# Two transformer layers on one core: the down product's block products in another order, and four smaller moves around the norms

**Profile.** One profiled execution on the slowest core, in us unless ns is written; L12 is line 12 of the kernel. 1 busy time (PEld: TensorE's weight loads), 2 busy tenths in 40 slices (PEclk: granted clock), 3 DMA queues, 4 the chain that ended last, 5 costly groups with the idle time before them and its releaser, 6 DMA issues.

```text
span 3316.8 us, 49012 instructions
## 1 busy us (share of the span) xinstructions
PE 3130.9 (94%) x19954; PEld 2830.8 (85%) x19954; DVE 2140.4 (65%) x3443; ACT 1203.1 (36%) x1985; POOL 653.9 (20%) x450
## 2 busy tenths in 40 slices
PE   5999999999789999999989998999997999999998
PEld 4998766668689999999979986666696999999998
DVE  5894745555878878878766847455416544454986
ACT  3222445553342232233342324455525323223332
POOL 0001232212012222231010103222220222231400
PEclk7997989999889999999999979999998999999999
DMA  6210000005424444476221100000220222224752
GB/s 270 93 39 6 13 5 5 3 21 198 140 79 139 124 131 137 123 272 200 63 112 42 31 1 14 5 3 3 83 74 34 73 80 80 62 78 144 247 167 78
DMA packets 109153, 287.96 MB, mean 87 GB/s; under 512 B 10560, under 2 KB 14080, under 8 KB 104576
## 3 DMA queue, kind: packets, MB, share of 16 engines
q1 hardware_dynamic: 108928, 284.82, 26.0%
HBM read 234.81 MB, written 49.98 MB: 86 GB/s over the span
## 4 chain that ended last, share of the span: by engine, by line
PE 72%; DVE 14%; ACT 5%; issue 4%; DMA 3%; SPq 1%; POOL 1%; DVEq 0%; ACTq 0%; POOLq 0%
PE ps L1493 29%; PE ps L1015 12%; PE ps L1406 7%; PE ps L1522 4%; DVE dots_o L2604 2%; PE ps L1371 2%; PE ps L1240 2%; PE ps L1393 2%; PE ps L1392 2%; PE ps L1394 2%; DVE wr L2768 2%; DVE gd L2770 1%; PE ps L1182 1%; DVE pmx L2494 1%; PE ps L1142 1%
## 5 line engine op out<-in xcount | busy, mean ns | idle before, releaser
L1493 PE MATMUL ps<-t_low,wr 128*128 128x288 f32 x4224 | 581.3, 299 | 21.6 <-ACT diag L1960 10.6
L1493 PEld LDWEIGHTS ps<-t_low,wr 128*128 128x128 f32 x4224 | 575.6, 192 | 22.8 <-issue 17.6
L1522 PE MATMUL ps<-gd,wr 128*128 128x288 f32 x3696 | 503.4, 299 | 22.4 <-DVE z L2814 21.6
L1522 PEld LDWEIGHTS ps<-gd,wr 128*128 128x128 f32 x3696 | 501.0, 191 | 24.6 <-issue 13.5
L1493 PE MATMUL ps<-t_up,wr 128*128 128x288 f32 x3168 | 440.4, 300 | 19.2 <-DVE t_up L2632 10.8
L1493 PEld LDWEIGHTS ps<-t_up,wr 128*128 128x128 f32 x3168 | 433.1, 192 | 24.0 <-issue 15.8
L1015 PE MATMUL ps<-a_hi,w_halves 128*128 128x384 f32 x1992 | 411.7, 337 | 13.7 <-DVE a_lo L2149 5.0
L1015 PEld LDWEIGHTS ps<-a_hi,w_halves 128*128 128x128 f32 x1992 | 349.3, 188 | 24.1 <-issue 7.5
L2494 DVE TENSOR_REDUCE pmx<-ps 128x1 f32<-128x384 f32 (+1 forms) x400 | 213.5, 542 | 175.4 <-PE ps L1371 171.6
L1406 PE MATMUL ps<-pt,va 128*128 128x512 f32 (+1 forms) x608 | 302.1, 579 | 0.0
L1823 ACT ACTIVATE pt<-ps 128x512 f32<-128x512 f32 (+1 forms) x304 | 175.7, 579 | 254.3 <-PE ps L1394 252.0
(11 more groups left out here) (336 smaller groups left out, 4744.9 us busy)
## 6 DMA issues: line engine op xcount, KB each, us to landing
acts<-z SPq DMA_DIRECT2D x44, 576.0 KB, 7.2
f_raw<-wgu SPq DMA_DIRECT2D x24, 1024.0 KB, 6.2
wada_f<-wada_c SPq DMA_DIRECT2D x96, 256.0 KB, 2.7
f_raw<-wdn SPq DMA_DIRECT2D x88, 256.0 KB, 3.1
z<-wgu SPq DMA_DIRECT2D x20, 1024.0 KB, 6.5
gd_raw<-acts SPq DMA_DIRECT2D x66, 288.0 KB, 3.5
w_raw<-win SPq DMA_DIRECT2D x32, 512.0 KB, 3.6
wada_o<-wada_b SPq DMA_DIRECT2D x24, 512.0 KB, 4.4
```

The costliest lines, as they stand in the source:

```text
L1493: mm = MM(ps[:, bank + j, 0:QC], wr[:, w_slot(f, i), w, ks], t[:, a, k, j * QC:(j + 1) * QC], start=(first and k == 0 and n == 0), stop=(k ...
L1522: mm = MM(ps[:, D_BANK[2 * o + e], 0:QC], wr[:, d_slot(st), w, os_], gd[:, st % DR, a, e * QC:(e + 1) * QC], start=(fresh and f == 0 and v ...
```

**Timings so far.**

| what | value |
|---|---|
| median of 3 runs | 3325.09 us (3321.22 to 3326.13) |
| the profiled execution's own time | 3318.58 us |
| its span | 3316.8 us |
| PE busy | 3130.9 us, 94% |
| VectorE (DVE) busy | 2140.4 us, 65% |
| ScalarE (ACT) busy | 1203.1 us, 36% |
| GpSimd (POOL) busy | 653.9 us, 20% |
| stretch 0 to 101 us: PE busy, granted clock | 57.93 us, 0.81 |
| stretch 3049 to 3311 us (down product, layer 1): PE, VectorE, GpSimd busy | 251.57, 202.38, 36.52 us |
| DMA | 287.96 MB, mean 87 GB/s |

**Computes.**

```python
sh1, sc1, g1, sh2, sc2, g2 = jnp.split(jax.nn.silu(cond) @ p['w_ada'] + p['b_ada'], 6, axis=-1)
h = rmsnorm(x, p['norm1_g']) * (1 + sc1) + sh1
q_m, k_m, v_m, o_m, gate_m, conv_in, cq_raw, ckv_raw, krope = split_in(h @ p['w_in'])
...
x = x + g1 * mix
h2 = rmsnorm(x, p['norm2_g']) * (1 + sc2) + sh2
gu = h2 @ p['ffn_w_gu']
x = x + g2 * ((jax.nn.silu(gu[..., :D_FF]) * gu[..., D_FF:]) @ p['ffn_w_down'])
```

**Patch.** The down product runs its block products in the order 2, 5, 3, 1, 6, 7, 4 instead of 2, 1, 6, 7, 4, 5, 3, and builds the sums in place in another way: VectorE makes all of them (eight instructions for each of the 11 blocks, as before), GpSimd makes none. The staging of group loads is four deep instead of two, the first four groups are loaded at steps 1 to 4, and one weight block is loaded once more for product 6. The ring of activations has 5 places instead of 6. The quarters are folded in another order, so that the last part writes channels 512 to 1023 of the first half of the tokens, and the result's last quarter is stored in four pieces.

Beside it: the condition rows are loaded ahead of the first modulation weights, whose vector part comes in three pieces (4, 3, 3) instead of two (7, 3), and the last three modulations are made before the wait for TensorE's; of the first seven feed-forward weights three are split ahead of the second norm's root and four around it; the reciprocal of a norm and the spreading of its rows go by thirds.

```diff
-DR = 6
+DR = 5
-ADA_CUTS = (0, 7, 10)
+ADA_CUTS = (0, 4, 7, 10)
...
-        ORDER_D = (2, 1, 6, 7, 4, 5, 3)
-        LOADS_D = {2: 3, 1: 1, 6: 0, 7: 2, 4: 2, 5: 0, 3: 1}
-        QUARTER_D = (0, 0, 2, 3, 1, 3, 2)
-        GROUP_AT = [14 + 17 * f // 10 for f in range(FH)]
+        ORDER_D = (2, 5, 3, 1, 6, 7, 4)
+        LOADS_D = {2: 2, 5: 0, 3: 3, 1: 1, 6: 0, 7: 1, 4: 2}
+        QUARTER_D = (0, 3, 2, 0, 2, 3, 1)
+        FOLDED = {3: 0, 4: 2, 5: 1}
+        GROUP_AT = [7 + 13 * f // 10 for f in range(FH)]
+        GROUP_LOAD = [1, 2, 3, 4] + [GROUP_AT[f] - 2 for f in range(4, FH)]
...
                     sp.dma_start(vecs[:, :], vec[bass.ds(l, 1)].rearrange("a p n -> (a p) n")).then_inc(vec_in.sem, 16)
+                    sp.dma_start(crow[:, :, :], crow_d).then_inc(crow_in.sem, 16)
                     for p in range(2):
                         part = slice(ADA_CUTS[p], ADA_CUTS[p + 1])
                         sp.dma_start(wada_v[:, part], wada_b[:, part]).then_inc(ada1_vin[p].sem, 16)
                         if p == 0:
-                            sp.dma_start(crow[:, :, :], crow_d).then_inc(crow_in.sem, 16)
                             sp.dma_start(wada_p[:, :, :, :], wada_a[:, 0:ADA_PE]).then_inc(ada1_in.sem, 16)
...
                 sp.wait_ge(const_in.sem, 48)
+                if l == 0:
+                    part = slice(ADA_CUTS[2], ADA_CUTS[3])
+                    sp.dma_start(wada_v[:, part], wada_b[:, part]).then_inc(const_in.sem, 16)
...
-                    if f >= 2:
-                        sp.wait_ge(f_s.sem, f_s.at(l, summed_nth(f - 2)))
-                        sp.wait_ge(f_g2.sem, f_g2.at(l, w_summed_nth(6, f - 2)))
-                    sem = g_in[f % 2]
-                    activation(b22[:, f], FH + f, 1, sem)
-                    activation(stage_b[:, f % 2], f, 1, sem)
+                    if f >= 4:
+                        sp.wait_ge(f_s.sem, f_s.at(l, summed_nth(f - 4)))
+                    sem = group_in[f % 4]
+                    activation(t2_of(f), f, 1, sem)
+                    activation(stage_b[:, f % 4], f, 0, sem)
                     down_weight(s2_of(f), f, 1, sem)
-                    down_weight(stage_w[:, f % 2], FH + f, 1, sem)
+                    down_weight(stage_w(f), FH + f, 1, sem)
+
+                def load_third(f):
+
+                    sp.wait_ge(f_s.sem, f_s.at(l, step_summed_nth(6, f - 4) if f >= 4 else summed_nth(FH - 1)))
+                    down_weight(stage_w(f), f, 1, group_in[f % 4])
...
-            sp.dma_start(quarter(yout, 2), quarter(x, 2)).then_inc(y_out.sem, 16)
+            for o in range(4):
+                sp.wait_ge(f_res.sem, f_res.at(DEPTH - 1, 48 + 2 * (o + 1)))
+                sp.dma_start(yout[:, 4 + o, 0:HALF], x[:, 4 + o, 0:HALF]).then_inc(y_out.sem, 16)
...
                 def rows(which):
 
-                    pe.wait_ge(rs_inv.sem, rs_inv.at(l, which + 1))
-                    for b in range(NB):
-                        mm = MM(ps[:, b, 0:BLK], ones[32 * b:32 * b + 1, :], normed[32 * b:32 * b + 1, 2, :], start=True, stop=True)
-                    mm.then_inc(rs_row.sem, 1)
+                    for j in range(NB):
+                        pe.wait_ge(rs_inv.sem, rs_inv.at(l, NB * which + j + 1))
+                        if j == 2:
+                            pe.wait_ge(rs_rows.sem, rs_rows.at(l, NB * which + 1))
+                        for b in range(NB):
+                            mm = MM(ps[:, j % 2 * NB + b, 0:P], ones[32 * b:32 * b + 1, :], normed[32 * b:32 * b + 1, 2, COLUMNS[j]], start=True, stop=True)
+                        mm.then_inc(rs_row.sem, 1)
...
-                            act.wait_ge(f_res.sem, f_res.at(l - 1, 48 + 2 * min(c + 1, 4)))
+                            act.wait_ge(f_res.sem, f_res.at(l - 1, 48 + 2 * max(c - 3, 0)))
...
-                        for i in order_of(0):
+                    square(1, n - 16)
+                    if n == 22:
+                        for i in order_of(0)[0:3]:
                             weight_high(0, i)
-                    square(1, n - 16)
 
                 act.wait_ge(w_used.sem, w_used.at(l, 24))
-
-
+                for i in order_of(0)[3:5]:
+                    weight_high(0, i)
                 big_root(1)
+                for i in order_of(0)[5:7]:
+                    weight_high(0, i)
                 big_rows(1)
...
                         first_modulation(0)
+                        first_modulation(1)
                     statistics(0)
                     if l == 0:
+                        first_modulation(2)
                         dve.wait_ge(ada1_used.sem, ada1_used.at(l, 1))
-                        first_modulation(1)
...
                     if n == 22:
                         weight_sums(0, 0)
                         weight_sums(0, 1)
-                        for i in order_of(0):
-                            weight_low(0, i)
+                for i in order_of(0)[0:3]:
+                    weight_low(0, i)
                 dve.wait_ge(z_free_d.sem, z_free_d.at(l, 10))
                 statistics(1)
+                for i in order_of(0)[3:7]:
+                    weight_low(0, i)
...
                 def group_sum(f):
 
-                    dve.wait_ge(g_in[f % 2].sem, g_in[f % 2].at(l, 64 * (f // 2 + 1)))
-                    link(TT(t2_of(f), t2_of(f), b22[:, f], ALU.add))
-                    TT(t2_of(f), t2_of(f), stage_b[:, f % 2], ALU.subtract).then_inc(f_s.sem, 1)
+                    dve.wait_ge(group_in[f % 4].sem, group_in[f % 4].at(l, 64 * (f // 4 + 1)))
+                    TT(t2_of(f), t2_of(f), stage_b[:, f % 4], ALU.subtract)
+                    TT(s2_of(f), s2_of(f), stage_w(f), ALU.add).then_inc(f_s.sem, 1)
...
+                    if i == 3:
+                        link(TT(s2_of(f), s2_of(f), a11[:, f], ALU.subtract))
+                        TT(d_raw(st), d_raw(st), s2_of(f), ALU.subtract).then_inc(f_s.sem, 1)
+                    if i == 6:
+                        dve.wait_ge(group_in[f % 4].sem, group_in[f % 4].at(l, 64 * ((FH + 3 - f % 4) // 4) + 16 * (f // 4 + 1)))
+                        TT(a11[:, f], a11[:, f], stage_w(f), ALU.subtract)
+                        TT(t2_of(f), b22[:, f], t2_of(f), ALU.subtract).then_inc(f_s.sem, 1)
                     if i == 7:
-                        TT(d_raw(st), a11[:, f], d_raw(st), ALU.subtract)
                         TT(ring, b22[:, f], ring, ALU.subtract).then_inc(f_s.sem, 1)
                     if i == 4:
                         TT(ring, ring, t2_of(f), ALU.subtract).then_inc(f_s.sem, 1)
-                    if i == 3:
-                        TT(d_raw(st), d_raw(st), s2_of(f), ALU.subtract).then_inc(f_s.sem, 1)
-                    if i == 5:
-                        TT(a11[:, f], s2_of(f), a11[:, f], ALU.add)
-                        TT(t2_of(f), b22[:, f], t2_of(f), ALU.subtract).then_inc(f_s.sem, 1)
...
-                for f in range(FH):
-                    pool.wait_ge(g_in[f % 2].sem, g_in[f % 2].at(l, 64 * (f // 2 + 1)))
-                    pool.wait_ge(d_in[f % 4].sem, d_in[f % 4].at(l, d_landed(f)))
-                    own.link(G.tensor_tensor(s2_of(f), s2_of(f), stage_w[:, f % 2], ALU.add))
-                    G.tensor_tensor(s2_of(f), s2_of(f), a11[:, f], ALU.subtract).then_inc(f_g2.sem, 1)
```

More of the change, by code:

```diff
@@ L176, in build @@
         gd = sb("gd", [P, DR, 2, HALF], F32R, hx)
-        stage_b = sb("stage_b", [P, 2, HALF], F32, hx)
+        stage_b = sb("stage_b", [P, 4, HALF], F32, hx)
         b22 = sb("b22", [P, FH, HALF], F32, hx)
@@ L301, in build @@
         a11 = sb("a11", [P, FH, KH * P], F32, s8)
-        stage_w = sb("stage_w", [P, 2, KH * P], F32, s8)
+        stage_w0 = sb("stage_w0", [P, 2, KH * P], F32, s8)
         s2_a = sb("s2_a", [P, 9, KH * P], F32, s8)
@@ L305, in build @@
         s2_b = sb("s2_b", [P, FH - 9, KH * P], F32, s8)
+        stage_w1 = sb("stage_w1", [P, 2, KH * P], F32, s8)
         s8.close()
@@ L354, in d_raw, with stage_w @@
             return f_raw[:, piece_of(st) % 4 // 2, piece_of(st) % 2 * KH * P:(piece_of(st) % 2 + 1) * KH * P]
+        def stage_w(f):
+            return (stage_w0, stage_w1)[f % 4 // 2][:, f % 2]
         def t2_of(f):
@@ L392, in build @@
         FIRST = ((0, slice(0, SEQ)), (1, slice(SEQ, BLK))), ((1, slice(BLK, 2 * BLK)),), ((1, slice(2 * BLK, TOK)),)
+        COLUMNS = [slice(j * P, (j + 1) * P) for j in range(NB)]
         ORDERS = ((1, 2, 5, 3, 6, 7, 4), (1, 6, 5, 2, 7, 3, 4))
@@ L438, in piece_of @@
             p, i, f = part_of(st)
-            return FH * (2, 7, 4, 3).index(i) + f
+            return FH * (2, 3, 4).index(i) + f
         def d_landed(st):
@@ L465, in summed_nth, with step_summed_nth @@
             return 2 * FC + f + 1
[L467 to L471, removed]
+        def step_summed_nth(i, f):
+            return 2 * FC + FH + FH * (3, 6, 7, 4).index(i) + f + 1
         EVICTED = ("b", "u", "c12", "c21", "g1")
@@ L525, in build @@
         rs_root = sig("rs_root", 2)
```

(91 more changed lines are left out.)

**Forecast.** The prediction took chains at the stage borders and, inside the down product, TensorE with VectorE close behind as the bound. Its terms summed to 30 us, 28 after new waits: 3297 us, range 3282 to 3314, faster 0.88.

**Effect.** The edit hardly moved the run time (+0.25%).

The changed kernel is slower: 3330.5 us, median of 19 runs, against 3320.8 us for the kernel before, taken beside it. The ratio is 1.0025, with a 95% interval from 1.0018 to 1.0031. The forecast was 28 us less; 10 us more came.

What follows compares the result with a forecast made beforehand.

Steps and rivals of the forecast that it cites:

- new waits: Whole kernel: some of the 30 us sum is lost to new waits, leaving 28 us.
- Second norm: Layer 0, behind the last projection matmul: most of VectorE's low halves move behind the last residual, 4 us less.
- Down product: Both layers: 6 of the 14 us above the matmuls' 247 us come back in each, 12 us.
- The way to slower: Down product's start: four group loads hold up blocks' loads, blocks 3 and 6 lag, 20 us per layer, 3335 us; slower 0.06.
- Start: Last three modulations go ahead of the wait for TensorE's, condition rows load sooner: 7.35 us go, counted as 8.
- Reciprocals by thirds: Norms: reciprocals overlap with the row products, but four low halves follow them on VectorE; 1.5 us over all norms.
- Squares ahead of the last fold: Layer 1's norm: half of the squares need not wait for the last fold, 2.5 us less.
- The end: Last store, now in four parts: 2 us less of the 4.9 us behind the last fold.
- GpSimd's sums slowed VectorE: Down product: while GpSimd sums, a VectorE low half of 512 columns takes 1.70 us instead of 0.68.

**Why the prediction was wrong.**

The forecast was 28 us faster, and the kernel became 10 us slower (ratio 1.0025). The prediction summed what VectorE, GpSimd and TensorE save and set 2 us against it for new waits; two waits of SyncE, the engine that issues the transfers, cost some 33 us, as the run with both out of the way shows (3299.1 us). **The main cause is a store that now starts too late.** The change moved the last low halves of the first feed-forward weights behind the second norm's statistics. SyncE waits for the last of them before it reloads the raw weights, and the store of the last residual chunks stands behind that reload in its order. The norm's scaling overwrites the residual and so waits for the store to land: VectorE idles 9.7 us in layer 0, and the way from the last projection matmul to the first scaling grew from 16.3 to 20.3 us there and from 10.5 to 19.3 us in layer 1. With the store alone moved ahead of the reload the kernel took 3310.3 us, 0.9959 of the time before and 22 us less than the changed one, and these ways were 10.5 and 9.6 us; with the moved halves put back instead it took 3314.3 us (0.9982). How much of the delay is the wait and how much the 1024 KB of the reload that pass ahead of the store was not separated. The second wait, in the down product, cost some 10 us (below).

Point by point:

- **Second norm: 4 us were forecast for layer 0. This is the step that failed.** The prediction took from VectorE's queue what stood ahead of the last residual, and did not ask who waits for the moved low halves: SyncE does, and the store behind it. With the store out of the way the move and the thirds together bring 5.8 us in layer 0 (16.3 to 10.5) and 0.9 us in layer 1; as they stood they cost 4.0 and 8.9 us. The 4 us were right for the move by itself: with the halves put back the rows came some 14.4 us after the last projection matmul, so some 3.9 us of the 5.8 are its share.
- **Down product: 6 us less in each layer were forecast, 1.7 and 2.5 us more came.** Behind its start the new order without GpSimd's sums did more than was forecast: the 66 steps from step 11 on take 215.1 us in layer 0 (1471.07 to 1686.17), where 66 x 24 matmuls at 0.134 us are 212 and the kernel before took some 228 (an estimate from its matmul rows). But the first 11 steps take 50.8 us, where they took some 36 before: 12 us more of it are idle time, and some 3 us a lower granted clock (0.90 in this stretch). The load of group 0 (the operands of the first of the 11 sums that are built in place) at step 1 brings with it a wait for the end of the gate and up product, and the loads of step 2 stand behind it: they left at 1422 us, when TensorE was already in the down product. With the groups moved to steps 4 to 7 each down product took 6 us less (0.9996 of the time before); with the wait alone put back they took as long as in the changed kernel (1.0024). Once the groups and the store are both moved, 8.8 us of idle time remain there in layer 0 and 5.6 in layer 1, with the DMA engines full at 388 GB/s; loading 1.18 MB of other data later took 2.4 and 0.9 us off, so how much of it is bytes was not settled.
- **The way to slower** that the prediction named, early group loads that hold up the steps' own loads so that block products 3 and 6 fall behind (20 us in each layer), is half of what happened: the loads of the steps were late, but first of all by a wait and not by the 4.4 MB of the four groups, and block products 3 and 6 did not fall behind.
- **Start: 8 us were forecast and came.** The first full projection chunk starts at 84.65 us instead of 92.61. But 4.8 us are lost again by 300 us: the same matmuls start at 292.40 us instead of 295.54. TensorE ran longer at the lower clock there (below); no run isolated that.
- **Reciprocals by thirds: 1.5 us over all norms.** With the weight halves put back the second norm of layer 1 took 8.8 instead of 10.5 us, 1.7 us in one norm, and some 1.8 us were the thirds' in layer 0, so they bring more than the forecast. The four low halves that now follow them take 0.8 us of it back in layer 1 (9.6 us with the store out of the way). In the first norm of layer 1 nothing came: from the reciprocal to the first scaling it was 4.84 us before and 4.78 us with the store and the groups both moved, as two low halves of weights (2.2 us) now fill the time.
- **Squares ahead of the last fold: 2.5 us were forecast, 0.1 came** (9.76 us from the last down matmul to the reciprocal before, 9.66 with the store and the groups both moved). By the code the squares have two buffers, so only two can run ahead.
- **The end: 2 us were forecast, 1.8 came** (6.1 us from the last matmul to the end before, 4.3 after).

With the store and the groups both moved the kernel took 3299.1 us, 0.9926 of the time before (0.9912 to 0.9941); the forecast, 3297 of 3325 us, was 0.9915. That these come so close is in part luck. Read from the traces, the terms of that kernel are some 3 us at the start, 7 in the second norms, 7 in the down products and 2 at the ends, some 19 in all, where 8, 5.5, 12 and 4.5 were forecast, with the thirds counted among the norms. What its sum left out was SyncE, whose waits the change touched twice.

That GpSimd's sums slowed VectorE, as the prediction had it, is seen in the two traces. The low halves of summed weights, minimum/median/maximum ns, before and after:

```profile
L2768 DVE TENSOR_TENSOR wr<-s_a,wr x18: 678/685/1783, 1486.1 to 3144.6; 128x512 fp32r<-128x512 f32 x18
```

```profile
L2792 DVE TENSOR_TENSOR wr<-s_a,wr x36: 684/691/696, 1464.8 to 3238.0; 128x512 fp32r<-128x512 f32 x36
```

The longest took 1783 ns while GpSimd worked and 696 ns without it. The Trainium skill says why, on its page "SBUF — State Buffer", section "SBUF: two separate sides": VectorE's instructions with two SBUF inputs and GpSimd's share a pair of ports as an exclusive lock, and whoever comes second waits for the whole instruction. The trace agrees: a low half of 1.78 us is 1.1 us longer than one alone, which is less than one whole GpSimd sum, and the GpSimd sums beside it take 1.36 to 1.88 us each, any waits of their own included.

**What to carry to other kernels.**

When work is moved on one engine, list who waits for it, and above all what stands behind those waits in the order of the engine that issues the transfers: a wait there delays every load and store behind it, whether they need it or not. A load that is moved earlier takes its wait along, so look at which loads it now stands in front of. A transfer that is only just hidden before a change (here the store showed by 0.7 us as soon as the norm's rows came sooner, with the moved halves put back) belongs into the sum with its landing time, and so do the bytes that stand ahead of it.

**What the runs showed of the hardware.**

Of the 8 us won at the start, 4.8 were lost again in a stage of small matmuls in layer 0, behind the projections of the first norm, where the granted clock fell to 0.50, which is 1.2 of 2.4 GHz. Stretches of 13 us of the kernel before, then of the kernel after, shifted by the 8 us (window, its us, busy us and instructions of PE, PEld, DVE, ACT and POOL, granted clock, DMA share, GB/s):

```profile
266.00:279.00 13.00, 12.48 (x94) 11.58 (x94) 4.34 (x12) 5.26 (x11) 2.94 (x2) 0.79 0.01 1
279.00:292.00 13.00, 13.00 (x70) 11.91 (x71) 3.94 (x13) 1.28 (x4) 0.61 (x1) 0.50 0.00 0
292.00:305.00 13.00, 13.00 (x87) 10.27 (x83) 8.06 (x24) 2.89 (x10) 1.23 (x2) 0.80 0.01 2
```

```profile
258.00:271.00 13.00, 12.46 (x72) 11.96 (x72) 4.36 (x12) 4.97 (x11) 2.92 (x2) 0.57 0.00 1
271.00:284.00 13.00, 13.00 (x67) 11.98 (x67) 3.94 (x13) 1.59 (x5) 0.61 (x1) 0.50 0.00 0
284.00:297.00 13.00, 13.00 (x76) 10.66 (x74) 4.30 (x12) 1.61 (x6) 0.61 (x1) 0.62 0.00 1
```

The same work was to come 8 us sooner. An estimate from these shares: if each stretch at neither level has a part at 1.0 and one at 0.5, the clock fell at about 273.5 us before and 259.8 us after, and returned at about 297.2 and 293.9 us: 34 us at the lower level instead of 24. The same matmuls behind it (L1267 before, L1283 after) start at 295.5 and 292.4 us, 3.1 us apart instead of 8. With the store alone moved ahead, and with the store and the groups both moved, they start at 292.5 and 292.1 us. Why the clock fell sooner against the work was not tried.
